# Second norm of a transformer step spread over three engines, with its first two query blocks interleaved by chunk

**Profiler page.** The page is one execution under the profiler, slowest core; times in us unless marked ns, Lnnn a source line. Parts: engine busy times, 40 slices in busy tenths (PEclk is TensorE's granted clock), DMA queues, the critical chain, the costliest instruction groups (busy, mean ns, idle before and its releaser), DMA issues.

```text
span 4435.4 us, 70153 instructions
## 1 busy us (share of the span) xinstructions
PE 4275.2 (96%) x29520; PEld 3948.2 (89%) x29520; DVE 2861.5 (65%) x3898; ACT 1277.1 (29%) x1432; POOL 975.1 (22%) x619
## 2 busy tenths in 40 slices
PE   6999999999889699999999999999999999999997
PEld 3777777776579699999999999999999999999996
DVE  2498211313543423888888588887777788878885
ACT  2000101111122112433444344443333333333332
POOL 1000000001000000000000222227777455545430
PEclk8999999997789899999999999999999999999999
DMA  9111211117753122666666588889999999989984
GB/s 387 47 58 56 80 51 63 56 59 277 304 192 102 68 76 90 204 205 205 204 203 203 190 322 323 313 304 393 381 391 381 340 335 326 335 315 326 332 318 147
DMA packets 248783, 993.97 MB, mean 224 GB/s; under 512 B 42920, under 2 KB 127336, under 8 KB 168728
## 3 DMA queue, kind: packets, MB, share of 16 engines
q1 hardware_dynamic: 152376, 652.83, 41.5%
q0 software_dynamic: 48320, 279.88, 16.4%
q10 hardware_dynamic: 47904, 58.74, 3.6%
HBM read 917.71 MB, written 73.64 MB: 224 GB/s over the span
## 4 chain that ended last, share of the span: by engine, by line
PE 92%; DMA 4%; DVE 3%; issue 0%; ACT 0%; SPq 0%; POOL 0%; DVEq 0%; ACTq 0%; POOLq 0%
PE PS L2259 14%; PE PS L2260 14%; PE PS L2261 14%; PE PS L2134 12%; PE PS L2348 6%; PE PS L2350 6%; PE PS L2349 6%; PE PS L2137 5%; DMA arena<-in_w_ada 2%; PE PS L1898 2%; PE PS L2322 2%; PE PS L2238 2%; PE PS L2240 2%; PE PS L2239 2%; DMA arena<-in_peer_v 1%; PE PS L2172 1%
## 5 line engine op out<-in xcount | busy, mean ns | idle before, releaser
L2259 PE MATMUL PS<-h_hi,blk_hi 128*128 128x256 f32 (+1 forms) x4608 | 1377.7, 299 | 41.4 <-DVE h_lo L1639 31.4
L2261 PE MATMUL PS<-h_hi,blk_lo 128*128 128x256 f32 (+1 forms) x4608 | 1367.8, 297 | 2.0 <-issue 2.0
L2260 PE MATMUL PS<-h_lo,blk_hi 128*128 128x256 f32 (+1 forms) x4608 | 1368.0, 297 | 0.8 <-issue 0.8
L2259 PEld LDWEIGHTS PS<-h_hi,blk_hi 128*128 128x128 f32 x4608 | 878.6, 191 | 43.5 <-issue 23.1
L2260 PEld LDWEIGHTS PS<-h_lo,blk_hi 128*128 128x128 f32 x4608 | 879.2, 191 | 2.3 <-issue 2.3
L2261 PEld LDWEIGHTS PS<-h_hi,blk_lo 128*128 128x128 f32 x4608 | 878.6, 191 | 2.5 <-issue 2.5
L1645 DVE TENSOR_TENSOR blk_lo<-arena,blk_hi 128x2048 fp32r<-128x2048 f32 x272 | 623.5, 2292 | 269.8 <-ACT blk_hi L1027 252.0
L746 POOL DMA_INDIRECT arena<-in_peer_v,attw x256 | 476.6, 1862 | 823.3 <-DVE arena L1761 734.1
L2348 PE MATMUL PS<-co_hi,ev_hi 128*128 128x320 f32 x2048 | 634.6, 310 | 8.2 <-DVE ev_lo L1795 5.6
L2349 PE MATMUL PS<-co_lo,ev_hi 128*128 128x320 f32 x2048 | 634.0, 310 | 0.0
L2350 PE MATMUL PS<-co_hi,ev_lo 128*128 128x320 f32 x2048 | 633.9, 310 | 0.0
(11 more groups left out here) (437 smaller groups left out, 4627.4 us busy)
## 6 DMA issues: line engine op xcount, KB each, us to landing
arena<-in_peer_ut SPq DMA_DIRECT2D x256, 1024.0 KB
arena<-in_peer_v SPq DMA_DIRECT2D x256, 512.0 KB
arena<-in_w_ada SPq DMA_DIRECT2D x48, 2048.0 KB, 9.8
arena<-in_w_f SPq DMA_DIRECT2D x17, 2048.0 KB, 8.1
activation_scratch<-arena ACTq DMA_DIRECT2D x128, 160.0 KB
gate_scratch<-arena ACTq DMA_DIRECT2D x10, 2048.0 KB, 14.3
arena<-activation_scratch SPq DMA_DIRECT2D x32, 640.0 KB
arena<-gate_scratch SPq DMA_DIRECT2D x32, 640.0 KB
```

Of the source, the lines that this page charges most:

```text
L2259: mm(out, hi[:, c], h_part[0][:, c, cols], start=c == 0, stop=False)
L2260: mm(out, hi[:, c], h_part[1][:, c, cols], start=False, stop=False)
L2261: ins = mm(out, lo[:, c], h_part[0][:, c, cols], start=False, stop=c == KC - 1)
```

**Starting point.**

| what | value |
|---|---|
| time, median of three runs | 4433.37 us (4431.55 to 4442.91) |
| span of the profiled execution | 4435.4 us |
| TensorE matmuls busy | 4275.2 us (96%) |
| VectorE / ScalarE / GpSimd busy | 65% / 29% / 22% |
| chain that ended last | 92% TensorE, 4% DMA, 3% VectorE |
| TensorE idle ahead of block 0's first three pauses for a low part | 21.20, 5.12 and 5.12 us |
| granted TensorE clock, 1485 to 1495, 1495 to 1505, 1525 to 1535 us | 0.50, 0.50, 1.00 |

**Reference program.**

```python
x = x + (g1[:, None] * mix).astype(x.dtype)
h = _rms(x, norm_gain[1]) * (1.0 + sc2[:, None]) + sh2[:, None]
x = x + (g2[:, None] * _peer(h, peer_wq, peer_keys, peer_u, peer_v)).astype(x.dtype)
# in _peer, by blocks:
q = (xb @ w_q).reshape(PEER_BLOCK, PEER_HEADS, 2, PEER_DQ // 2)
scores = jnp.einsum('bhsd,hskd->bhsk', q, sub_keys).astype(jnp.float32)
sv, si = lax.top_k(scores, PEER_TOPK)
```

**Patch.** VectorE keeps only the product with the inverse root. ScalarE applies the prompt's scale and shift in place; GpSimd applies the samples' scale and shift in two products over four chunks. The last two residual stores are issued ahead of the first three loads of query weights. TensorE does query blocks 0 and 1 together, four chunks of one and then of the other; block 2 follows, then scores 0 and 1, block 3 and scores 2, and then the loop as before. ScalarE's splits of blocks 1 and 2 and VectorE's of block 1 move in between the groups. Some semaphores are shared to make room for two new ones, and loops over the query blocks lose their first round.

```diff
# sync engine (DMA issue)
+            save_x(14)
+            save_x(15)
             sp.wait_ge(prod_made, KC)
             for n in range(3):
                 load_block(a["w_q"][n], n, n)
-            save_x(14)
-            save_x(15)
...
# GpSimd
+            for g in range(4):
+                cs, wide = slice(4 * g, 4 * g + 4), [P, 4, NSEQ, SLEN]
+                hs = h2c[:, cs, TP:T].rearrange("p c (b t) -> p c b t", t=SLEN)
+                pool.wait_ge(h_made, g + 1)
+                step(pool.tensor_tensor(hs, hs, sc9[:, cs, 1:NCOND].unsqueeze(3).broadcast_to(wide), ALU.mult))
+                pool.tensor_tensor(hs, hs, mod[:, 48 + 4 * g:52 + 4 * g, 1:NCOND].unsqueeze(3).broadcast_to(wide),
+                                   ALU.add).then_inc(h_samples, 1)
...
# ScalarE
             def normed_high(g):
                 act.wait_ge(h_made, g + 1)
                 for c in range(4 * g, 4 * g + 4):
+                    act.activation(h2c[:, c, 0:TP], h2c[:, c, 0:TP], ACT.Identity, scale=sc9[:, c, 0:1],
+                                   bias=mod[:, 48 + c, 0:1]).then_inc(h_prompt, 1)
+                act.wait_ge(h_samples, g + 1)
+                for c in range(4 * g, 4 * g + 4):
+                    act.wait_ge(h_prompt, c + 1)
                     act.activation(h_part[0][:, c], h2c[:, c], ACT.Copy).then_inc(h_hi_made, 1)
...
             high(0, 0, 16)
-            for g in range(4):
+            normed_high(0)
+            high(1, 1, 16)
+            for g in range(1, 4):
                 normed_high(g)
-            high(1, 1, 16)
-            with act.Fori(0, NQ // 3) as i:
+            high(2, 2, 16)
+            query_out(0, 0)
+            for n in (1, 2):
+                query_out(n, n)
+                high(n + 2, (n + 2) % 3, 32)
+            with act.Fori(0, 4) as i:
                 for k in range(3):
-                    query_out(i * 3 + k, k)
-                    high(None, (k + 2) % 3, i * 16 + 16 * ((k + 2) // 3 + 1))
+                    query_out(i * 3 + (k + 3), k)
+                    high(None, (k + 2) % 3, i * 16 + 16 * ((k + 5) // 3 + 1))
...
# VectorE
             def normed(g):
                 cs = slice(4 * g, 4 * g + 4)
-                step(tt(h2c[:, cs], xres[:, cs], rstd[:, :].unsqueeze(1).broadcast_to([P, 4, T]), ALU.mult))
-                hs = h2c[:, cs, TP:T].rearrange("p c (b t) -> p c b t", t=SLEN)
-                wide = [P, 4, NSEQ, SLEN]
-                step(tt(hs, hs, sc9[:, cs, 1:NCOND].unsqueeze(3).broadcast_to(wide), ALU.mult))
-                step(tt(hs, hs, mod[:, 48 + 4 * g:52 + 4 * g, 1:NCOND].unsqueeze(3).broadcast_to(wide), ALU.add))
-                for c in range(4 * g, 4 * g + 4):
-                    ins = ts(h2c[:, c, 0:TP], h2c[:, c, 0:TP], sc9[:, c, 0:1], mod[:, 48 + c, 0:1], ALU.mult, ALU.add)
-                ins.then_inc(h_made, 1)
-                dve.wait_ge(h_made, g + 1)
+                tt(h2c[:, cs], xres[:, cs], rstd[:, :].unsqueeze(1).broadcast_to([P, 4, T]), ALU.mult).then_inc(h_made, 1)
...
             for g in range(1, 4):
                 normed(g)
                 normed_low(g - 1)
+                if g == 1:
+                    low(1, 1)
             dve.sem_inc(norm_made, 1)
             normed_low(3)
-            low(1, 1)
...
# TensorE
-            query_block(0, 0)
-            with pe.Fori(0, NQ // 3) as i:
+            def first_blocks():
+
+                for g in range(4):
+                    for n in range(2):
+                        if g == 0:
+                            pe.wait_ge(blk_lo_made, n + 1)
+                            pe.wait_ge(blk_out, n + 1)
+                        hi, lo = (x[n][:, :].rearrange("p (c n) -> p c n", n=P) for x in (blk_hi, blk_lo))
+                        for c in range(4 * g, 4 * g + 4):
+                            pe.wait_ge(h_lo_made, c + 1)
+                            for x, cols in enumerate((ROW_COLS, DENSE_COLS)):
+                                out = bank(2 * n + x, 0, cols.stop - cols.start)
+                                mm(out, hi[:, c], h_part[0][:, c, cols], start=c == 0, stop=False)
+                                mm(out, hi[:, c], h_part[1][:, c, cols], start=False, stop=False)
+                                ins = mm(out, lo[:, c], h_part[0][:, c, cols], start=False, stop=c == KC - 1)
+                        if g == 3:
+                            ins.then_inc(blk_made, 1)
+
+            first_blocks()
+            query_block(2, 2)
+            scores(0, 0)
+            scores(1, 1)
+            query_block(3, 0)
+            scores(2, 2)
+            with pe.Fori(0, 4) as i:
                 for k in range(3):
-                    query_block(i * 3 + (k + 1), (k + 1) % 3)
-                    scores(i * 3 + k, k)
+                    query_block(i * 3 + (k + 4), (k + 1) % 3)
+                    scores(i * 3 + (k + 3), k)
```

More of the change, by code:

```diff
@@ L334, in build @@
         sq_made, sq_used, ms_made, root_made = sem("sq_made"), sem("sq_used"), sem("ms_made"), sem("root_made")
-        norm_made, mod_made = sem("norm_made"), sem("mod_made")
+        norm_made, h_samples = sem("norm_made"), sem("h_samples")
         mod1_made = sem("mod1_made")
@@ L360, in build @@
             sem("s5_ready"))
-        glu_w_in, s5_dt, s5_sum = sem("glu_w_in"), sem("s5_dt"), sem("s5_sum")
+        glu_w_in, h_prompt, s5_sum = sem("glu_w_in"), sem("h_prompt"), sem("s5_sum")
         gla_oatt, s5_exp = sem("gla_oatt"), sem("s5_exp")
@@ L728, in _ @@
             pool.dma_start(o["n_p"], m_nlast).then_inc(m_stored, 16)
+            h2c = h2T[:, :].rearrange("p (c t) -> p c t", t=T)
+            mod, sc9 = (x[:, :].rearrange("p (c n) -> p c n", n=NCOND) for x in (modT, scaleg))
+            for g in range(4):
[5 more added lines that the diff above has]
+                                   ALU.add).then_inc(h_samples, 1)
             pool.wait_ge(norm_made, 2)
@@ L813, in _ @@
             act.activation(s_par[:, 0], vec[:, V_LDT:V_LDT + 16], ACT.Exp).then_inc(s5_exp, 1)
-            act.wait_ge(s5_dt, 1)
+            act.wait_ge(s5_ang, 1)
             act.activation(s_par[:, 3], s_par[:, 1], ACT.Exp).then_inc(s5_exp, 1)
-            act.wait_ge(s5_ang, 1)
+            act.wait_ge(s5_ang, 2)
             act.activation(s_par[:, 4], s_par[:, 4], ACT.Sin).then_inc(s5_trig, 1)
@@ L1225, in _ @@
             step(tt(par[2], lim, par[0], ALU.mult))
-            tt(par[1], lre, par[0], ALU.mult).then_inc(s5_dt, 1)
+            tt(par[1], lre, par[0], ALU.mult).then_inc(s5_ang, 1)
             step(ts(par[11], par[2], 1.0 / (2 * np.pi), ROUNDER, ALU.mult, ALU.add))
@@ L1572, in _ @@
                         mix_low(c)
-            modulation_late(3).then_inc(mod_made, 1)
+            modulation_late(3).then_inc(mod1_made, 1)
             mix_low(10)
@@ L2221, in _ @@
             ml_sum(HEADS - 1)
-            pe.wait_ge(mod_made, 1)
+            pe.wait_ge(mod1_made, 12)
             pe.wait_ge(mix_lo_made, KC - 1)
@@ L2256, in block_product @@
                     for c in range(KC):
-                        if isinstance(n, int) and n == 0 and x == 0:
-                            pe.wait_ge(h_lo_made, c + 1)
                         mm(out, hi[:, c], h_part[0][:, c, cols], start=c == 0, stop=False)
```

**Predicted.** TensorE was taken to set the time nearly everywhere, waiting for VectorE where the change acts. Terms 7.6 + 10.2 + 2 - 2.5 gave 17.3 us off 4433.4, so 4416 us, range 4407 to 4427.

**Effect.** The edit hardly moved the run time (-0.42%).

| what | before | after |
|---|---|---|
| time, median | 4434.84 us (4431.55 to 4442.91, 5 runs) | 4416.84 us (4415.1 to 4420.09, 5 runs) |
| time of the profiled execution | not listed | 4416.28 us |
| its span | 4435.4 us | 4414.6 us |
| TensorE matmuls busy | 4275.2 us | 4268.0 us |
| ScalarE, GpSimd busy | 1277.1, 975.1 us | 1289.1, 991.1 us |

The ratio of the times is 0.9958, 95% interval [0.9945, 0.997]: 0.42% faster (0.30 to 0.55%), 18 us by the medians.

A forecast was written before the change was run, and what follows sets the result against it.

The forecast's parts named there:

- First product: Ahead of TensorE's first query product: 5.7 us from the shorter norm path plus the 1.87 us store wait, together 7.6 us.
- 1.87 us wait for the residual stores: Before VectorE's norm: with the stores issued first, its 1.87 us wait for them goes.
- GpSimd's two small products: In the path to the first product: they hide behind the path of about 8.3 us, unless several times slower than supposed.
- ScalarE's four affines: In the path to the first product: estimated 2.2 us from 2.40 for four wider copies, hidden behind that path.
- Pauses and clock: TensorE's early query groups: both 5.12 us pauses go, 10.2 us; fewer products at half the granted clock give about 2.
- 5.3 against 6.3 us: Per group: VectorE needs about 5.3 us, TensorE has 6.3 us of two blocks' work for it, so both pauses go.
- Given back: Scores 1 and block 3 wait for VectorE to copy out scores 0 and then split block 3, about 2.5 us lost.
- The strongest way to the other side: Loaded ScalarE, or GpSimd beside busy VectorE, delays every group 5 us, clock low through both blocks; ends at about 4437 us.

**Why the prediction was right, and where one term was off.**

The forecast was 4416 us from a sum of 17.3 us; the kernel took 4416.84 us, 18.0 us below the median before (ratio 0.9958, interval [0.9945, 0.997]). That the two times lie within 1 us is partly luck: the stage where the change acts gave 16.24 us and not 17.3, with one term 1.95 us short and another 0.78 us over, and nothing measured here accounts for the other 1.8 us between the medians.

**The main cause.** The norm stage got shorter: from the sum-of-squares product that opens the second norm to the copying out of query block 3 the kernel took 92.79 us before and 76.55 us after, 16.24 us less. TensorE is busy without a gap behind it (80.00 of 80 us from 1575 to 1655 us, before and after), and from block 3 to the end the six profiled executions, of this kernel, the one before and four variants, took 2857.4 to 2864.0 us, so what the stage gains reaches the end, to within these 6.6 us. All of it needs both halves. With blocks 0 and 1 interleaved but the norm left on VectorE the stage took 83.52 us and the kernel 4425.17 us (ratio 0.997 [0.9957, 0.9983]); with the norm spread but the blocks one after the other it took 82.73 us (0.94 us of the gain being a sum of squares that ran faster in that execution) and 4429.11 us (0.9985 [0.9975, 0.9995]). Both of these keep the stores ahead of the loads (1.84 us); without that and the faster sum of squares they gain 7.4 and 7.3 us. With the stores' 1.84 us these add up to 16.6 us, against 16.24 for the whole change, so the two halves count about the same and neither carries the other. In the first, VectorE makes a group (four of the norm's sixteen chunks) in about 8 us and TensorE still pauses 1.28 and 1.48 us; in the second, TensorE has only one block's short row part to do for a group and pauses 2.13 us twice at half the clock. Together no pause is left.

**First product, forecast 7.6 us earlier: 5.65.** This is the term that was mis-sized. The 1.87 us wait for the residual stores went as forecast (1.84 us; with the stores behind the loads again it came back as 1.84). The rest, from the norm's start to TensorE's first query product, was to give 5.7 us and gave 3.81: the first product came 10.22 us after the norm's start instead of the forecast 8.3. The step that failed is that GpSimd's two small products (the samples' scale and shift) would hide behind VectorE's work. Its first pair took 2.61 and 2.82 us beside a busy VectorE, against 0.63 and 0.64 us for the second pair, of which one ran while VectorE waited and the other had begun (1497.24) before VectorE's next instruction (1497.32). ScalarE stood 2.66 us waiting for it, and VectorE 1.24 us behind ScalarE. With the same two products on VectorE (0.43 and 0.42 us) the first product came 8.96 us after the norm's start, 1.26 us sooner. That execution's stage was 1.97 us shorter; the other 0.71 go with a clock that rose sooner in it. ScalarE's four affines (the prompt's scale and shift) were mis-sized too, 2.93 us against an estimate of 2.2, but ScalarE was waiting for GpSimd when they were done, so it cost nothing.

Where GpSimd's time went is read from two ends, as no row shows the blocking itself. Its first product ended at 1493.67 us, 0.50 us after VectorE's weight split (1490.89 to 1493.17) that had begun just ahead of it; the second ended at 1496.57, 0.49 us after VectorE's norm product (to 1496.08). Read so, each waited for one VectorE instruction to end and then did its own half microsecond. VectorE pays as well: that norm product took 2.98 us where it takes 2.55, and four low parts took 3.18 and 3.64 where they take 2.77. The Trainium skill, "SBUF — State Buffer", section "Who interferes with whom", says that a VectorE instruction with two SBUF inputs contends with a GpSimd instruction that reads SBUF, and that the order of issue decides which of the two blocks. All of these VectorE instructions have two such inputs, and the trace agrees: GpSimd's two products took 2.61 and 2.82 us behind them and 0.63 and 0.64 us when they came first.

**Pauses and clock, forecast 10.2 + 2 us: 13.02.** From the first product to block 1 copied out the kernel took 41.36 us before and 28.34 after. The two pauses of 5.12 us are gone, 10.24 us, as forecast from what a group costs VectorE against the quarter of two blocks that it gives TensorE. The margin was thinner than the forecast's 5.3 against 6.3 us: with its low parts stretched to 3.64 us a group cost VectorE 6.03 us (1503.05 to 1509.08), and TensorE's quarter of two blocks takes 6.4 (a block is 12.80 us, from the copying out of block 1 to that of block 2). The remaining 2.78 us go with the clock: before, TensorE stopped twice and the first product at full speed came 20.3 us after the first product (1522.64 against 1502.34), and after the change, with no stop, 5.6 us (1504.23 against 1498.64). Ahead of that, 42 products took 10.06 us before, pauses left out, where 0.12 us each, their step at full speed, makes 5.0; after the change 23 took 5.59 us where full speed makes 3.1 (0.12 us over 256 columns, 0.15 over 320). So the low clock cost an estimated 5.0 us before and 2.5 after, restarts behind the pauses included, which is 2.5 of the 2.78. Over the six profiled executions the first product at full speed came 3.2 to 5.6 us after the first product in the four kernels that interleave the blocks, and 18.2 and 20.3 us after it in the two that don't.

**Given back, forecast 2.5 us: 2.43.** From block 1 to block 3 copied out the kernel takes 30.26 us instead of 27.83. 1.95 us of that are two waits on VectorE: 1.20 us ahead of scores 1, until scores 0 are copied out, and 0.75 us ahead of block 3, until its split behind that copy is done. With the old order of blocks neither wait was there. The other 0.48 us was not traced.

**What stays open.** 16.24 us are explained; the medians differ by 18.0 us, and the interval reaches from 13 to 24 us, so the stage alone covers the result. In the two profiled executions the stretch behind block 3 is 6.51 us shorter after the change (2863.87 and 2857.36 us). I do not put this down to the change: with the interleaving alone that stretch was 2863.95 us, with the other three variants 2857.9 to 2858.3, and the ten runs of the kernel with the spreading alone reached from 4420.4 to 4432.6 us. Of the 6.51 us, 5.6 lie in the last long run of products, the one with the expert values (910.1 us from its first start to its last before, 904.5 after), where TensorE waited 5.6 us for VectorE's low parts before and 1.2 us after. What sets these waits was not tried.

The strongest way to the other side, every group held up by 5 us with the clock low through both blocks, did not happen: GpSimd held up the first group only, since in later groups its two products took 1.03 to 1.08 us each, or less, and TensorE by then had work in stock.

**What to carry to other kernels.**

When one engine feeds another group by group, price the group on the feeder against the work that it releases on the consumer, and move both until the second is longer: here neither spreading the norm (pauses 5.12 to 2.13 us) nor giving TensorE a second block per group (5.12 to about 1.4 us) was enough, and both together left none. Work moved to GpSimd should be priced beside what VectorE does at that moment and not by its own size: 0.63 us became 2.6 to 2.8 us, and with the two left on VectorE at 0.42 us each TensorE's first product came 1.26 us sooner. A short store that another engine waits for belongs ahead of long loads on the same queue (a wait of 1.84 us here).

**What the runs showed of the hardware that was not expected.**

- A GpSimd product of 128x256 floats took 0.63 us while VectorE was mostly idle, 1.03 to 1.08 us between short VectorE subtractions, and 2.60 to 2.83 us beside VectorE instructions of 2.3 and 3.0 us, ending 0.5 us after each of them.
- VectorE's own instructions grew beside it: 2.55 to 2.98 us for a norm product, 2.77 to 3.64 us for four low parts; with GpSimd idle they were 2.55 and 2.76 us.
- A ScalarE affine with a scale and a shift per partition over 512 columns took 0.73 us (2.93 us for four), where a copy over 576 columns took 0.60 us (2.40 for four).
